# Spread weights in sixteen places, made four at a time, and combines 18 slots behind the dots

## What was changed

The spreads get eight more places, so that a spread waits for the combine of four quads back. ScalarE no longer makes one spread in each slot, 20 behind: in four slots of each 16 (19, 21, 23 and 25 slots after the head's first) it makes four. TensorE takes a combine 18 slots behind, where it was 20. GpSimd's order of gathers, with LAG at 20, and the eight places of v stay. The scratch for descriptors of the gathers goes from 4096 to 2048.

```diff
 LAG = TOPK + 4
+COMBINED = LAG - 2
+SPREADS = 2 * V_RING
+SPREAD_AT = TOPK + 3
...
+        spread_more = sb("spread_more", [P, SPREADS - V_NEAR, QUAD], F32)
...
         def spread_row(g):
-            at = g % V_RING
+            at = g % SPREADS
             if final_place(g) >= 0:
                 return final_spread[:, final_place(g), :]
-            return spread_near[:, at, :]
+            return spread_near[:, at, :] if at < V_NEAR else spread_more[:, at - V_NEAR, :]
...
+        def combined(t, s, n):
+            return (t, s, n - COMBINED) if n >= COMBINED else (t - 1, 1 - s, PICKS + n - COMBINED)
...
             # TensorE, body and last
-                        if n >= LAG or t > 0:
-                            combine(*lagged(t, s, n))
+                        if n >= COMBINED or t > 0:
+                            combine(*combined(t, s, n))
...
-                    for n in range(LAG):
-                        combine(*lagged(t, s, n))
+                    for n in range(COMBINED):
+                        combine(*combined(t, s, n))
...
             # ScalarE, spread
-                    if V_RING <= g < SLOTS - FINAL:
-                        act.wait_ge(v_used, (g - V_RING) // SIDE + 1)
+                    if SPREADS <= g < SLOTS - FINAL:
+                        act.wait_ge(v_used, (g - SPREADS) // SIDE + 1)
...
             # ScalarE, body and last
-                        if n >= LAG or t > 0:
-                            spread(*lagged(t, s, n))
+                        since = PICKS * t + n - SPREAD_AT
+                        if since >= 0 and since % TOPK in range(0, 2 * SIDE, 2):
+                            first = TOPK * (since // TOPK) + SIDE * (since % TOPK // 2)
+                            for g in range(first, first + SIDE):
+                                spread(g // PICKS, g // PICKS % 2, g % PICKS)
...
-                    for n in range(LAG):
-                        spread(*lagged(t, s, n))
+                    for n in range(PICKS - TOPK, PICKS):
+                        spread(t - 1, 1 - s, n)
...
-    nc = _bacc.Bacc("TRN2", target_bir_lowering=False, num_devices=1, dynamic_dma_scratch_size=4096)
+    nc = _bacc.Bacc("TRN2", target_bir_lowering=False, num_devices=1, dynamic_dma_scratch_size=2048)
```

## What the kernel has to compute

```python
def per_block(inp):
    xb, eb, gb = inp
    act = jnp.einsum('bthkd,btd->bthk', u[eb], xb).astype(jnp.float32)
    w = (gb * jax.nn.gelu(act, approximate=False)).astype(v.dtype)
    return jnp.einsum('bthk,bthkd->btd', w, v[eb])
```

## Baseline

| What | us |
|---|---|
| median of three runs | 3429.83 |
| the profiled execution, its own time | 3428.05 |
| its span in the trace | 3426.1 |
| TensorE matmul busy | 2897.1 (85%) |
| VectorE busy | 2259.7 (66%) |
| GpSimd busy | 1851.0 (54%) |
| ScalarE busy | 1090.5 (32%) |
| software queue (the gathers) | 805.40 MB, 59.3% of 16 engines |
| hardware queue (streams, loads, stores) | 282.04 MB, 21.7% |

### Its profile

How to read it: one execution, slowest core, us unless ns; L and a number is a source line. 1 busy time by engine, 2 the same in 40 slices (tenths; PEclk the granted TensorE clock), 3 DMA queues, 4 the chain that set the end, 5 groups by cost and what they waited for, 6 DMA issues and landing times.

```text
span 3426.1 us, 40438 instructions
## 1 busy us (share of the span) xinstructions
PE 2897.1 (85%) x14096; PEld 1939.7 (57%) x14096; DVE 2259.7 (66%) x4939; ACT 1090.5 (32%) x2864; POOL 1851.0 (54%) x1672
## 2 busy tenths in 40 slices
PE   9999999999999667767766537799999879999994
PEld 7878876666655324323432205477776556777771
DVE  3450027877228788988888889965656787665665
ACT  3420025455113324334334213332222322322222
POOL 3342201222005777777777667775665676666565
PEclk9999999999999877889887666899999978999997
DMA  4322236333257999999999999999999999999998
GB/s 150 128 88 97 94 115 225 108 98 114 101 219 286 409 409 409 401 410 397 403 394 409 409 397 388 409 409 409 409 409 409 409 409 405 409 409 409 409 409 342
DMA packets 312859, 1089.82 MB, mean 318 GB/s; under 512 B 33232, under 2 KB 56400, under 8 KB 309344
## 3 DMA queue, kind: packets, MB, share of 16 engines
q0 software_dynamic: 221184, 805.40, 59.3%
q1 hardware_dynamic: 91488, 282.04, 21.7%
HBM read 1051.59 MB, written 35.72 MB: 317 GB/s over the span
## 4 chain that ended last, share of the span: by engine, by line
DMA 24%; PE 23%; DVE 9%; POOL 9%; issue 5%; ACT 1%; POOLq 0%; DVEq 0%; ACTq 0%
DMA arena<-in_v_dram,idx_v 18%; PE small L1926 6%; POOL arena L1773 6%; PE acc L1808 6%; DMA arena<-in_u_dram,idx 5%; PE wide L1943 5%; DVE arena L2343 2%; PE small L1914 2%; POOL arena L1757 1%; DVE far_rows L2343 1%; POOL far_rows L1757 1%; PE wide L1848 1%; DVE idx_v L2573 1%; DVE gates_v L2573 0%; PE wide L1833 0%
## 5 line engine op out<-in xcount | busy, mean ns | idle before, releaser
L1773 POOL DMA_INDIRECT arena<-in_v_dram,idx_v x752 | 790.7, 1051 | 446.5 <-PE acc L1808 247.1
L1808 PE MATMUL acc<-arena 128*32 128x512 f32 x3008 | 495.8, 790 | 408.2 <-DMA arena<-in_v_dram,idx_v 355.9
L1757 POOL DMA_INDIRECT arena<-in_u_dram,idx x480 | 509.7, 1062 | 362.1 <-DVE idx L2576 188.3
L1808 PEld LDWEIGHTS acc<-arena 128*32 128x32 f32 x3008 | 103.4, 130 | 667.5 <-issue 567.1
L1926 PE MATMUL small<-pwq 128*128 128x256 f32 x2048 | 466.6, 381 | 1.8 <-ACT memory_tables L2204 1.6
L1926 PEld LDWEIGHTS small<-pwq 128*128 128x128 f32 x2048 | 386.3, 190 | 83.7 <-issue 28.6
L2343 DVE CUSTOM_DVE_ANT_0 arena<-arena,wide 128x1024 f32<-128x1024 f32 x294 | 354.5, 1214 | 99.2 <-DMA arena<-in_u_dram,idx 96.3
L1757 POOL DMA_INDIRECT far_rows<-in_u_dram,idx x288 | 305.0, 1059 | 116.8 <-issue 73.8
L2343 DVE CUSTOM_DVE_ANT_0 arena<-arena,h 128x1024 f32<-128x1024 f32 x186 | 224.5, 1221 | 168.2 <-DMA arena<-in_u_dram,idx 167.9
L2214 ACT ACTIVATE arena<-small 128x256 f32<-128x256 f32 x128 | 49.4, 386 | 656.7 <-PE small L1926 656.7
L2103 ACT ACTIVATE arena<-comb,w_v 128x32 f32<-128x32 f32 x768 | 199.4, 311 | 155.1 <-PE acc L1808 103.5
(11 more groups left out here) (376 smaller groups left out, 5004.3 us busy)
## 6 DMA issues: line engine op xcount, KB each, us to landing
pwq<-in_uT_dram SPq DMA_DIRECT2D x128, 512.0 KB, 9.0
pwq<-in_v_dram SPq DMA_DIRECT2D x128, 512.0 KB, 6.8
arena<-in_w_nat_dram SPq DMA_DIRECT2D x6, 2048.0 KB, 8.9
nat_dram<-stage SPq DMA_DIRECT2D x48, 256.0 KB, 2.2
arena<-in_v_dram,idx_v POOLq DMA_INDIRECT x752
scanT_dram<-stage SPq DMA_DIRECT2D x22, 512.0 KB, 2.9
arena<-in_w_tr_dram SPq DMA_DIRECT2D x18, 512.0 KB, 4.0
arena<-csT_dram SPq DMA_DIRECT2D x8, 1024.0 KB, 5.2
```

The costliest lines, as they stand in the source:

```text
L1757: pool.indirect_dma_start(out=u_row(g), out_offset=None, in_=peer_u, in_offset=bass.IndirectOffsetOnAxis(ap=idx[:, t % KEPT, n:n + 1], axis=0)
L1773: pool.indirect_dma_start(out=v_row(g), out_offset=None, in_=peer_v, in_offset=bass.IndirectOffsetOnAxis(ap=idx_v[:, t % KEPT, n:n + 1], a ...
L1808: last = pe.matmul(acc[c * QUAD:(c + 1) * QUAD, half * 512:(half + 1) * 512], spread_row(at), v_row(at)[:, half * 512:(half + 1) * 512], s ...
```

## Expected

The prediction took the transfers, at 409 GB/s, to bound the kernel from about 1140 us on. Of the combines' share of about 6 us it took 4 us: 3429.8 - 4 gives 3426 us, expected between 3415 and 3437 us.

## On the chip

The edit hardly moved the run time (+0.47%).

The changed kernel took 3445.98 us (median; 3441.97 to 3459.03), beside 3432.06 us for the kernel before in the same comparison. The ratio is 1.0047, with a 95% interval of 1.0035 to 1.0059: slower by some 14 to 16 us. The profiled execution took 3449.64 us, its span is 3447.6 us, 21.5 us above the span before, so this trace shows the loss larger than the medians do.

The account below looks back on a forecast made before the run.

Parts of the forecast that it names:

- The bound: From about 1140 us to the end, transfers bound the kernel at 409 GB/s; only 1370 to 2230 us runs below, by 14.4 us.
- The gain of 4 us: From 1370 to 2230 us, combines own 27.5/64.3 of 14.4 us, about 6 us; about two thirds, 4 us, is won.
- The stretches put at nothing: From 2230 us on the rate is already full, so nothing was taken; 1140 to 1370 us got no term.
- Spreads: From 1370 to 2230 us, ScalarE's 49.7 us wait goes and TensorE's 19.0 us nearly goes; neither is a limit by itself.
- The way to the other side: Next tile's front: combine's wait precedes transposes and projections, dots and u gathers come late, about 3438 us; slower by over 0.2%: 0.21.
- The descriptor scratch: Before gathers: the halved scratch points to a slower kernel if it makes GpSimd wait; no price given.

## Afterwards

### Why the prediction was wrong

The forecast was 3426 us, between 3415 and 3437; 3445.98 was measured. The main cause of the measured outcome: TensorE runs its program in order, and a combine (the matmuls that add four weighted v rows) taken two slots earlier waits for its v rows ahead of work that VectorE, directly or through ScalarE, needs. VectorE then comes late with its dots, and GpSimd with the u gathers that wait for them. With the combine alone put back to 20 slots, and all else left as changed, the kernel took 3429.82 us, 0.9995 of before. With the combine and the spread at 18 slots and nothing else changed, it took 3447.03 us, 1.0040 of before. That the order costs the time is shown by these runs. That it does so through TensorE standing in front of others' work is read from the traces: VectorE's wait for the cross-attention's value projection went from 9.7 to 40.6 us, that for ScalarE's copies in the dense pass from 189.5 to 356.0 us, and its wait for u rows fell from 263.5 to 48.8 us. GpSimd's waits for dots rose with them, from 77.8 to 327.2 us. Had the sooner gathers of v crowded out those of u, VectorE's wait for u rows would have risen. No run held the gathers of v back while leaving the combine early, so what speaks against this rival are the traces, not a run.

- *The bound.* The prediction took the transfers, at 409 GB/s, as the limit, with at most 14.4 us to win from 1370 to 2230 us. Nothing speaks against it: no variant was clearly faster than before, and the transfers lose their rate where the combines are early.
- *The gain of 4 us.* This step failed. It took GpSimd's 27.5 us of waits for combines as time that freeing the places sooner gives back. They did fall, to 9.2 us, but the waits for dots rose from 36.8 to 57.8 us: GpSimd needs both for its next gathers, and the new order paid for the one with the other. A share of lost rate put down to a wait is no gain unless the next wait in line is checked.
- *The stretches put at nothing.* This step failed too. The prediction priced only 1370 to 2230 us, said of the time from 2230 us on "the rate is already full and I take nothing", and gave 1140 to 1370 us, where the change acts too, no term at all. Full means nothing to win, and the prediction read it as nothing to lose. By the rates most of the loss is there: from 1140 to 1370 us the rate fell from 409 to 395 GB/s (7.9 us, an estimate), from 2230 to 2500 from 409 to 406 and from 2500 to 3000 from 408 to 404 (6.9 us together), beside 2.5 us from 1370 to 2230. With the early combines among the fronts (the next tile's attention and selection) alone, the rate from 1140 to 1370 us was 397; with the early combines in the dense pass alone the kernel took 3437.10 us, 1.0016 of before.
- *Spreads.* The prediction said that ScalarE's waits for a free place would go, that TensorE's waits for spreads would nearly go, and that neither is worth time by itself. From 1370 to 2230 us the first fell from 49.7 to 10.6 us. The second only fell from 19.0 to 11.0 (6.5 + 4.5), so that part missed. Worth nothing they were: with only the combine put back the time was that of the kernel before.
- *The way to the other side.* The prediction named, as its strongest rival, that the combine's wait now stands ahead of the transposes and projections of the next tile's front, so that VectorE, its dots and the u gathers come late, with 3438 us. That is the mechanism that came true for the fronts: with the early combines among the fronts alone the kernel took 3439.55 us. What the rival left out is that the dense pass (the last two tiles against all experts) has the same chain; the two halves cost 7.3 and 4.9 us, 12.2 together beside 13.9 for the whole. The rows before the change spoke for the rival: TensorE already waited 232.5 us for v rows from 1370 to 2230 us, so many combines came before their data as it was, and moving them earlier lengthened the wait (276.2 us after).
- *The descriptor scratch.* The prediction named its halving as pointing to a loss, without a price. It makes GpSimd wait and costs no time that was measured (1.0004, 0.9994 to 1.0014, with that change alone).

Why waits that rose by hundreds of microseconds cost only 14: VectorE's new waits took the place of its old ones for u rows. Of 263.5 us, 214.7 us went, and the waits for ScalarE's copies and for TensorE's two projections in the front rose by 166.5, 30.9 and 19.8 us, 217.2 us in all. An explanation that fits, but was read from one place only: short waits are hidden, because up to eight u rows are gathered or on their way, and the transfers run dry only where one is long enough to leave GpSimd with nothing to issue. Around 1285 us VectorE stood 10.22 us, GpSimd 7.35, and 3.4 us of transfer time were lost. No such place was followed in the dense pass.

### What to carry to other kernels

In an engine that runs in order, a step that mostly waits for data should not be moved earlier, ahead of work that others need; look at what ends its waits today. If it is the data, moving the step earlier buys no earlier finish, and whatever stands behind it in the program is late. A saturated stretch is also one that any new hole makes slower, so price the loss there even where no gain is possible. No run here tried the combine more than 20 slots behind, so whether later would be better still is open.

### What the runs showed of the hardware

With the descriptor scratch at 2048 as the only change, GpSimd stood before gathers without a release from another engine: from 1150 us on, its "issue" waits before u gathers were 343.1 us in all (203.0 + 140.1), beside 189.0 before (119.2 + 69.8), single ones up to 8.1 us. With 3072 in the changed kernel they were at most 0.3 us each. The added 154 us cost nothing measurable (ratio 1.0004), and the transfers kept their rate: 409 GB/s from 1140 to 1370 us and from 2230 to 3000. The Trainium skill, "DMA: Bandwidth & Descriptors", The descriptor swizzle, says that a transfer of 1 MiB to 128 partitions takes nine write descriptors on each of 16 engines. For these gathers of 512 KB the trace agrees: 221184 packets for 1536 gathers are 144, or 9 x 16, for each. The same page of the Trainium skill, section Terms, puts descriptors at 16 bytes, in rings in SBUF. If the scratch is bytes of such a ring for each engine, an estimate from that page of the Trainium skill is 2048/(9 x 16) = 14 gathers at a time, where the kernel may have 16 under way; no run here counted them.

A combine took TensorE 1.9 times as long at the lower clock. In the changed kernel the one at 1258.60 us took 3.64 us, the next, at 1268.82, took 1.92. The granted clock was 0.50 from 1258 to 1262.5 us and 1.00 from 1268.8 to 1270.8, the 1.2 and 2.4 GHz levels. It had been 1.00 from 1238 to 1240 us; then TensorE stood 4.69 us for v rows, and from 1248 to 1252 us and from 1253 to 1258.4 us it was 0.50. The kernel before has such pairs too (3.58 and 1.92 us), and the 188 combines ahead of the last four took 488.2 us (246.6 + 241.6) after and 495.8 before, so the combines' own time is no part of the difference.
